# Hybrid decoder layer: later fetch order of V', earlier copies, and bank-by-bank waits

**Profile.** How to read it: one execution, slowest core, us unless ns; L and a number is a source line. 1 busy time by engine, 2 the same in 40 slices (tenths; PEclk the granted TensorE clock), 3 DMA queues, 4 the chain that set the end, 5 groups by cost and what they waited for, 6 DMA issues and landing times.

```text
span 637.7 us, 11047 instructions; the slowest of 8 cores (630.2 to 637.7 us)
## 1 busy us (share of the span) xinstructions
PE 590.8 (93%) x3928; PEld 323.7 (51%) x3928; DVE 319.1 (50%) x467; ACT 302.5 (47%) x466; POOL 85.6 (13%) x129
## 2 busy tenths in 40 slices
PE   4589799599999999999999999989999999999995
PEld 1578655255555555555555555544555444444442
DVE  4345464352123474839393938477725723443453
ACT  2357566252114666574848484725996003122121
POOL 1000020000101131313131413142110000000000
PEclk9999999799999999999999999999999999999998
DMA  7996389996696453555353534258999400633342
GB/s 178 240 260 202 139 166 243 219 187 118 113 171 109 75 94 62 91 106 101 65 103 61 101 67 83 34 85 137 161 174 175 195 1 34 228 134 133 133 166 98
DMA packets 30406, 83.56 MB, mean 131 GB/s; under 512 B 11249, under 2 KB 11377, under 8 KB 26993
## 3 DMA queue, kind: packets, MB, share of 16 engines
q0 software_dynamic: 11952, 43.52, 39.6%
q1 hardware_dynamic: 18402, 39.34, 19.5%
HBM read 115.82 MB, written 10.55 MB: 198 GB/s over the span
## 4 chain that ended last, share of the span: by engine, by line
PE 67%; DMA 9%; DVE 9%; ACT 8%; issue 5%; DVEq 0%; POOL 0%; ACTq 0%; SPq 0%; POOLq 0%
PE ps L319 34%; PE ps L592 17%; DMA win<-w_in_r 5%; PE ps L582 4%; DMA xs<-xo 4%; PE ps L471 3%; PE ps L444 3%; DVE ip L1002 2%; PE ps L310 2%; ACT L732 1%; DVE ip L997 1%; ACT xmp L732 1%; DVE xmp L982 1%; ACT rp L727 1%; PE ps L480 1%
## 5 line engine op out<-in xcount | busy, mean ns | idle before, releaser
L319 PE MATMUL ps<-hnt,win 128*128 128x512 bf16 (+3 forms) x1616 | 298.6, 342 | 15.3 <-DMA win<-w_in_r 7.5
L319 PEld LDWEIGHTS ps<-hnt,win 128*128 128x128 bf16 x1616 | 142.4, 101 | 144.6 <-issue 22.9
L815 ACT ACTIVATE jk<-ps 128x512 bf16<-128x512 f32 x32 | 19.1, 597 | 110.3 <-PE ps L592 110.0
L319 PE MATMUL ps<-hntp,win 128*128 128x32 bf16 (+2 forms) x640 | 67.9, 258 | 3.5 <-DVE hntp L863 3.1
L592 PE MATMUL ps<-wout,yl 128*128 128x512 bf16 x256 | 60.0, 379 | 1.2 <-DVE yc L1134 1.2
L592 PE MATMUL ps<-wout,yc 128*128 128x512 bf16 x256 | 60.0, 379 | 0.0
L319 PEld LDWEIGHTS ps<-hntp,win 128*128 128x128 bf16 x640 | 44.7, 98 | 24.0 <-issue 3.9
L1177 POOL DMA_DIRECT2D win<-w_in_r x40 | 21.4, 536 | 224.6 <-PE ps L319 192.8
L618 ACT ACTIVATE jk<-xs 128x2048 bf16<-128x2048 f32 (+1 forms) x17 | 32.4, 1905 | 27.8 <-DMA xs<-xo 23.3
L1145 DVE TENSOR_TENSOR outt<-ps,npost 128x512 f32<-128x512 f32 x32 | 22.0, 690 | 46.1 <-ACT jk L815 46.0
L592 PEld LDWEIGHTS ps<-wout,yl 128*128 128x128 bf16 x256 | 25.0, 98 | 31.6 <-issue 1.6
(11 more groups left out here) (120 smaller groups left out, 665.7 us busy)
## 6 DMA issues: line engine op xcount, KB each, us to landing
win<-w_in_r POOLq DMA_DIRECT2D x40, 512.0 KB, 7.1
dg<-taps POOLq DMA_DIRECT2D x16, 640.0 KB, 7.3
xs<-xo SPq DMA_DIRECT2D x8, 1024.0 KB, 12.4
xs<-xp SPq DMA_DIRECT2D x8, 1024.0 KB, 9.7
wout<-w_out POOLq DMA_DIRECT2D x16, 512.0 KB, 14.2
xe<-xo SPq DMA_DIRECT2D x8, 1024.0 KB, 5.8
out<-outt SPq DMA_DIRECT2D x32, 256.0 KB, 2.2
vd<-v SPq DMA_DIRECT2D x8, 264.0 KB, 9.2
```

Source lines behind the costliest of these rows:

```text
L319: ins = e.matmul(out, lhsT=WIN[q % NWIN][:, k, :], rhs=rhs(k), start=(k == 0), stop=(k == KT - 1))
```

**Timings so far.**

| | before |
|---|---|
| time, median of 3 | 639.94 us |
| time of the profiled execution | 639.23 us |
| its span (core 6, the slowest) | 637.7 us |
| spans of the eight cores | 630.2 to 637.7 us |
| TensorE matmul busy | 590.8 us, 93% |
| VectorE busy | 319.1 us, 50% |
| ScalarE busy | 302.5 us, 47% |
| GpSimd busy | 85.6 us, 13% |
| DMA, mean over the span | 131 GB/s |
| mean granted TensorE clock, core 6 | 0.985 |

**Reference program.**

```python
def rms_norm(x, w): ...                 # mean of squares over 2048, rsqrt, times w

z = rms_norm(h, pre_norm_w) @ w_in + b_in          # (tokens, 2048) @ (2048, 5120)
x_lru, g_lru, u_conf, g_conf = z[:, :1024], z[:, 1024:2048], z[:, 2048:4096], z[:, 4096:]
# head group A: causal conv of width 4, gates r and i (64x64 blocks), linear recurrence
y_lru = rg_lru(causal_depthwise_conv(x_lru, ...), ...) * silu(g_lru)
# head group B: V = GLU, causal conv of width 31, LayerNorm over channels, SiLU, 1024x1024 projection
v = u_conf[:, :1024] * sigmoid(u_conf[:, 1024:])
v = silu(layer_norm(causal_depthwise_conv(v, ...), ...))
y_conf = (v @ pw_w + pw_b) * silu(g_conf)
y = concatenate([y_lru, y_conf]) @ w_out           # (tokens, 2048) @ (2048, 2048)
out = h + rms_norm(y, post_norm_w)                 # the 16 meta tokens dropped
```

**Modification.** Four edits. `fetch_v(0)` goes from ahead of `ship_v(3)` to behind `ship_v(4)`, and the other three quarters behind `ship_v(7)`. The copies of transposed tile 1 go ahead of the squares and the scaling of tile 2, those of tile 8 (the 32 tokens) ahead of the GLU of (1,1), and the transposes of tile 9 and their VectorE copy behind the `ua` projection and the GLU of (2,1). `stats(15)` goes from after the first `gc` projection to after the second. The output projection's wait for all 16 evacuations of the pointwise projection becomes a wait for each PSUM bank, and for all 16 only ahead of the first use of `YC` (cc = 8).

```diff
-            T_AT = {2: (9, None), 3: (10, 11), 4: (12, 13), 5: (14, 15), 6: (16, None), 7: (None, None)}
+            T_AT = {2: (None, 9), 3: (10, 11), 4: (12, 13), 5: (14, 15), 6: (16, None), 7: (None, None)}
...
                 if m == 0:
-                    stats(15)
                     conv4(True, 7, 0)
                     conv4(True, 7, 1)
                 elif m == 1:
+                    stats(15)
                     gates(True, 7, 0)
...
             e.wait_ge(S.v_yl, 8)
-            e.wait_ge(S.v_pw, 16)
...
             for cc in range(15):
                 if cc % 4 == 0:
                     e.wait_ge(d_wout[cc // 4], 64)
+                if cc == 8:
+                    e.wait_ge(S.v_pw, 16)
                 for dsl in range(4):
+                    if cc == 0 and dsl < 3:
+                        e.wait_ge(S.v_pw, 13 + dsl)
                     outproj(0, dsl, cc)
...
             for i in range(1, 6):
+                if i == 2:
+                    copy_t(1)
                 squares(i)
-                copy_t(i - 1)
+                if i != 2:
+                    copy_t(i - 1)
                 root(i)
...
             sigmoid_b(0, 1)
+            copy_t(8)
             sigmoid_b(1, 1)
-            copy_t(8)
...
             for i in range(1, 6):
+                if i == 2:
+                    copy_t(1)
                 prep(i)
-                copy_t(i - 1)
+                if i != 2:
+                    copy_t(i - 1)
                 scale(i)
...
             glu(0, 1)
+            copy_t(8)
             glu(1, 1)
-            copy_t(8)
...
+            glu(2, 1)
             copy_t(9)
-            glu(2, 1)
...
             load_x(16)
+            ship_v(3)
+            ship_v(4)
             fetch_v(0)
-            ship_v(3)
-            fetch_v(1)
-            ship_v(4)
             ship_v(5)
-            fetch_v(2)
             ship_v(6)
             ship_v(7)
+            fetch_v(1)
+            fetch_v(2)
             fetch_v(3)
```

**Outcome.** New time over old: 0.9897, so faster.

The changed kernel took 633.78 us (median), against 640.24 us for the kernel before on the same chip. The ratio is 0.9897, with a 95% interval of 0.9883 to 0.9912, so the change is 5.6 to 7.5 us faster.

What follows compares the result with a forecast made beforehand. The prediction took TensorE, busy 93% of the span, as the bound, so only its idle stretches could be won. Terms of 4 + 1 + 1.3 + 1.2 = 7.5 us off the slowest core gave 632.5 us, range 629 to 637.5.

Steps and rivals of the forecast that it cites:

- V' in the way of a weight tile: At 118.64 us, TensorE's 6.46 us wait: moving V' traffic away lands the weight tile 3 to 5 us earlier, counted as 4.
- The mis-sized term: the statistics: At the cast at 425.45 us: the moved statistics no longer hold TensorE, about 1.3 us gained.
- nothing else would wait for the later statistics: Statistics come some 4 us later, but ScalarE is then still behind the last gates, so no other wait arises.
- The copies: Moving tile 1's copies removes about half of a 3.90 us stall; 1 us reaches the weight queue through an earlier `halo`.
- The bank-by-bank waits: At 519.51 us, the output projection: waiting per bank gives back 1.18 us, counted as 1.2 and called certain.
- The danger named: Near 186 us, 24 V' transfers slow the first slots' taps and weights: 642 us; chance of slower 0.06.

**Why the prediction was right, and where it was not.**

The predicted 632.5 us (range 629 to 637.5) against 633.78 us measured: direction and size were right. But the sum came out for another reason than the one it gave. Its largest term was 4 us too high, another 2.7 us too low; that they made up for each other was luck.

- **Main cause of the outcome: the statistics matmuls no longer hold TensorE at 424 us.** In the kernel before, TensorE stood 2.30 us, waiting for ScalarE's cast of the last convolution group, and on the slowest core the 24 matmuls behind that gap ran in part at the clock's lower level (2.88 + 4.35 us instead of 1.90 + 3.62 us, 1.7 us more). With this move alone the kernel was 4.0 us faster (ratio 0.9937), and putting the statistics back into the changed kernel lost 4.9 us, give or take 1.2. The whole change gave 6.6 us. From the first `conv31` to the pointwise projection the move alone gave 4.1 us on cores where the clock had fallen (299.1 us before, 294.8 to 295.1 with it) and 2.4 us where it had not (297.4 before).
- **The step that failed: V' in the way of a weight tile.** The prediction said that small transfers of V' take DMA time from the weight tile that TensorE waits for at 118 us, and gave their move 4 us, the largest term. With the new order alone the kernel took 639.5 us, ratio 0.9996 (0.9985 to 1.0006): nothing. The small transfers had been issued from 99.67 us on, but stood behind 1 MB loads of x in the same queue, the last of which landed at about 125 us. From 80 to 119 us, by when the tile had landed, 208 small packets moved, and just as many when no transfer of V' was issued in that time. The prediction read the time of issue as the time of transfer. It also read 30.24 us of issue as load on the engines, when it was a queue that did not drain.
- **The mis-sized term: the statistics, 1.3 us predicted, 4.0 measured.** The prediction does not say how it comes to 1.3 us. It rests on the chain of waits, which shows the cast at 425.45 us and the matmuls behind it, ended at 426.80 us (1.35 us later), but not that TensorE had been idle since 423.90 us; its wait was 2.30 us. And it counted no time behind the gap, where the lower clock cost another 1.7 us on the slowest core. That nothing else would wait for the later statistics was right: they come some 2.6 us later, not 4, and in the changed trace the centring of `c` begins at 430.45 us, while the `rstd` it is to be multiplied with comes only at 437.5 us.
- **The copies, 1 us predicted, 0.8 measured** with them alone (ratio 0.9988, 0.9976 to 0.9999). The mechanism was right too: the first stall shrank, from 1.5 to 3.9 us by core to 1.5 us on all, and the weight tile was issued 0.86 us earlier. But most of what TensorE gains ahead of the full DMA stretch turns into a longer wait there: with the copies alone the mean wait for the tile grew from 7.21 to 8.17 us.
- **The bank-by-bank waits, 1.2 us predicted**, are 1.3 us in the traces: from the pointwise projection to the end 147.0 us without them and 145.6 to 145.7 us with them alone, on all eight cores. Timed alone, they gave 0.9 us (ratio 0.9986, 0.9974 to 0.9997).
- **The danger named, 24 transfers of V' together with the first slots' weights,** did not come. The DMA share from 190 to 222 us rose from 0.51 to 0.79, and TensorE was busy for 31.84 of those 32 us. Its price was reckoned high as well: 632.5 us, a stall of 6.5 and half of the 4 us given back make 641 us, not 642.

The parts add up: 0.9937 x 0.9996 x 0.9988 x 0.9986 = 0.9907, against 0.9897 (0.9883 to 0.9912) for all together.

What stays open is the stall near 118 us itself, 6 to 11 us on every core before and after. That the DMA engines are full there (share 1.03) is read from the traces; which of the loads ahead of the tile would have to move was not tried.

**What to carry to other kernels.**

An issue time is not a transfer time: before a transfer is blamed for another's delay, count its packets up to the moment that matters, and look at what stands ahead of it in its own queue. A gap on TensorE is to be priced with the matmuls behind it: compare their durations with the same matmuls elsewhere, for the clock can add to the wait, here 1.7 us to 2.3. And look at more than one core: that cost stood on two of eight in the trace before, one of them the slowest. Where a short job waits for another engine's last result, put a job of independent work ahead of it; here one that filled 1.7 us already gave 2.9 of the 4.0 us.

**What the runs showed of the hardware.**

- An idle time of 2.30 us on TensorE was followed by the lower clock on 29 of 40 cores and not on the other 11, at the same place of five kernels that differ elsewhere (one execution each; 2 of 8 cores in the kernel before). The lower level costs 1.7 us more there. An idle time of 0.57 us at that place was followed by it on none of 8 cores, and with no idle time there it fell on none of 16. Behind the stall at 119 us of the changed kernel (core 4) the granted clock was 0.50 from 119.3 to 122.5 us, and matmuls of 512 columns started 0.43 us apart (their weight loads at 119.70, 120.13 and 120.56 us); at the full rate 16 of them took 3.46 us from start to start (425.28 to 428.74 us after), 0.216 us each. The Trainium skill, "TensorE: Matmul & The Clock Gate", section "Wait — 56ns, not 53.3ns?", gives 426.7 ns at 1.2 GHz and 215.7 ns at 2.4 GHz for matmuls of 512 columns; the traces agree.
- Eight transfers of V', issued from 99.67 us on behind 1 MB loads, kept SyncE's queue issuing for 32 us, while up to 119 us no more small packets moved than in a kernel that had not issued them (208 in both). Eight such issues took 3.75 us at 190 us of the same trace. The long issue was a sign of what stood ahead in the queue, not of what the transfers cost.
